# Feeding two weight slots per arriving tile of rows in a two-layer hybrid decoder step

### Which function is being tuned?

```python
def _rmsnorm(x, g):
    return x * rsqrt(mean(x * x, -1) + 1e-6) * g
def _swiglu(x, w_gu, w_down):
    gate, up = split(x @ w_gu, 2)
    return (silu(gate) * up) @ w_down
def _rwkv7_time_mix(h, ...):          # layer 0
    xx = prev - h                     # prev: h shifted by one row
    xr, xw, xk, xv, xa, xg = [h + xx * mu[c] for c in range(6)]
    r = xr @ w_rkv[0]; k = xk @ w_rkv[1]; v = xv @ w_rkv[2]
    ...                               # low-rank decay, gates, 64x64 state per head, group norm
    return o @ w_o
def _short_conv_mix(h, conv0, w_in, conv_w, w_out):   # layer 1
    gate_b, gate_c, xin = split(h @ w_in, 3)
    u = gate_c * xin
    ...                               # conv: 3 taps over rows
    return (gate_b * conv) @ w_out
for i in range(2):
    x = x + 0.5 * _swiglu(_rmsnorm(x, ffn_norm[i, 0]), w_gu[i, 0], w_down[i, 0])
    x = x + mixer_i(_rmsnorm(x, mix_norm[i]))
    x = x + 0.5 * _swiglu(_rmsnorm(x, ffn_norm[i, 1]), w_gu[i, 1], w_down[i, 1])
y = _rmsnorm(x, final_norm)
```

### What does the change do?

A generator `dual(lag)` lays two slots side by side: for each row tile the first slot's six matmuls, and `lag` tiles behind them the second slot's six for an earlier tile. It is used with lag 3 for the first two slots of the key product and of both output products (`wo`, and the convolution's `scout`), and with lag 2 for the first feed-forward. The output products now wait for the weights of both slots before the first matmul. In all four feed-forwards VectorE splits the weights that follow the first slot before it waits for the norm. Two of the norms get an early Ln of one column ahead of the wait for their sum.

```diff
--- before.py
+++ after.py
@@ -105,6 +105,7 @@
         wlo = [at(f"w_lo{i}", [P, BIG * P], F32R) for i in range(2)]
         vec = at("vec", [P, KT, NVEC])
         con = at("con", [P, NCONST])
+        spare = at("spare", [P, 8])
         cin = at("cin", [P, KT * 2 * SEQS])
         shin = at("shin", [P, KT * SEQS])
         stage = at("stage", [P, KT, 2 + 2 * SEQS])
@@ -311,6 +312,8 @@
             pe.matmul(PS[:, 6, :n], con[:, K_ONES:K_ONES + P], acc[:, :n], start=True, stop=True).then_inc(ss_done, 1)
 
         def norm_act(act, norm, n):
+            if norm in (1, 6):
+                act.activation(spare[:, 0:1], con[:, K_ONES:K_ONES + 1], ACT.Ln)
             act.wait_ge(ss_done, norm + 1)
             act.activation(ms[:, :n], PS[:, 6, :n], ACT.Ln, bias=EPS, scale=1.0 / D).then_inc(root_ready, 1)
             act.wait_ge(root_ready, norm + 1)
@@ -332,6 +335,21 @@
             last.then_inc(out_sem, 1)
 
 
+        def dual(lag):
+
+            for step in range(KT + lag):
+                if step < KT:
+                    yield 0, step
+                if step >= lag:
+                    yield 1, step - lag
+
+        def pe_tile(pe, par, banks, k, n, xh, xl, shift=0):
+            for j in range(2):
+                for i, (w, v) in enumerate(passes(whi[par], wlo[par], xh, xl)):
+                    last = pe.matmul(PS[:, banks[j], shift:shift + n], w[:, (2 * k + j) * P:(2 * k + j + 1) * P], v[:, k, :n],
+                                     start=(k == 0 and i == 0), stop=(k == KT - 1 and i == 2))
+            return last
+
         def ffn_pe(pe, f):
             d = FFN[f]
             gu, down, n = stream[f"gu{f}"][0], stream[f"down{f}"][0], d["n"]
@@ -343,9 +361,23 @@
 
             if f in (1, 3):
                 pe.wait_ge(x_new, 8 * (2 if f == 1 else 5) + 6)
-            gu_slot(0, 0, fresh=True)
-            norm_pe(pe, {0: 0, 1: 2, 2: 3, 3: 5}[f], 0, n)
-            gu_slot(0, 1)
+            if f == 0:
+                pe_slot_wait(pe, gu)
+                pe.wait_ge(scaled, d["scaled"] + 2)
+                for par, k in dual(2):
+                    if par == 0:
+                        pe.wait_ge(xlo_ready, 8 * d["ver"] + k + 1)
+                    elif k == 0:
+                        pe_slot_wait(pe, gu + 1)
+                    elif k == KT - 2:
+                        norm_pe(pe, 0, 0, n)
+                    last = pe_tile(pe, par, (2 * par, 2 * par + 1), k, n, xhi, xlo)
+                    if k == KT - 1:
+                        last.then_inc(slot_used, 1)
+            else:
+                gu_slot(0, 0, fresh=True)
+                norm_pe(pe, {0: 0, 1: 2, 2: 3, 3: 5}[f], 0, n)
+                gu_slot(0, 1)
             with pe.Fori(1, FT // 2) as i:
                 for par in range(2):
                     gu_slot(i, par)
@@ -417,11 +449,13 @@
             def gu_slot(i, par, tiles, first=False):
                 s = 2 * i + par
                 if first:
+                    split_dve(dve, gu // 2 + i + 1, par, tiles)
                     norm_dve(dve, {0: 0, 1: 2, 2: 3, 3: 5}[f], n)
                 dve.wait_ge(slot_used, gub + s + 1)
                 dve.tensor_tensor(tmp[0][:, :n], PS[:, 2 * par, :n], rstd[:, :n], ALU.mult).then_inc(gate_scaled, 1)
                 dve.tensor_tensor(tmp[2][:, :n], PS[:, 2 * par + 1, :n], rstd[:, :n], ALU.mult).then_inc(scaled, 1)
-                split_dve(dve, gu // 2 + i + 1, par, tiles)
+                if not first:
+                    split_dve(dve, gu // 2 + i + 1, par, tiles)
                 dve.wait_ge(act_ready, FT * f + s + 1)
                 dve.wait_ge(scaled, d["scaled"] + s + 3)
                 dve.tensor_tensor(tmp[3][:, :n], tmp[1][:, :n], tmp[2][:, :n], ALU.mult).then_inc(h_ready, 1)
@@ -482,21 +516,24 @@
         def project_pe(pe, name, q, n, olo_base):
 
             first = stream[name][0]
-            for s in range(4):
+            pe.wait_ge(scaled, SCALED_BEFORE[name])
+            if name == "wo":
+                pe.wait_ge(mix_evac, MIX_GROUPS - 4)
+            for s in range(2):
                 pe_slot_wait(pe, first + s)
                 pe.wait_ge(x_new, 8 * q + 2 * s - 2)
+            for s, k in dual(3):
                 if s == 0:
-                    pe.wait_ge(scaled, SCALED_BEFORE[name])
-                    if name == "wo":
-                        pe.wait_ge(mix_evac, MIX_GROUPS - 4)
+                    pe.wait_ge(olo_ready, olo_base + k + 1)
+                last = pe_tile(pe, s, (2 * s, 2 * s + 1), k, n, ohi, olo)
+                if k == KT - 1:
+                    last.then_inc(slot_used, 1)
+            for s in range(2, 4):
+                pe_slot_wait(pe, first + s)
+                pe.wait_ge(x_new, 8 * q + 2 * s - 2)
                 banks = ((2 * s) % 4, (2 * s + 1) % 4)
                 for k in range(KT):
-                    if s == 0:
-                        pe.wait_ge(olo_ready, olo_base + k + 1)
-                    for j in range(2):
-                        for i, (w, v) in enumerate(passes(whi[s % 2], wlo[s % 2], ohi, olo)):
-                            last = pe.matmul(PS[:, banks[j], :n], w[:, (2 * k + j) * P:(2 * k + j + 1) * P], v[:, k, :n],
-                                             start=(k == 0 and i == 0), stop=(k == KT - 1 and i == 2))
+                    last = pe_tile(pe, s % 2, banks, k, n, ohi, olo)
                 last.then_inc(slot_used, 1)
 
         SCALED_BEFORE = {"wo": 2 + FT, "scout": 2 + 3 * FT + 12}
@@ -831,8 +868,18 @@
                                                  start=(n == 0 and i == 0), stop=(n == len(inner) - 1 and i == 2))
                     last.then_inc(mix_out, 1)
 
-            for s in range(4):
-                project(s, XK, s == 0, s == 3, PAD)
+            pe_slot_wait(pe, MIXB)
+            banks = [open_group(), open_group()]
+            for par, k in dual(3):
+                if par == 0:
+                    pe.wait_ge(xlo_ready, 8 * XK + k + 1)
+                elif k == 0:
+                    pe_slot_wait(pe, MIXB + 1)
+                last = pe_tile(pe, par, (banks[par], banks[par] + 1), k, T, xhi, xlo, PAD)
+                if k == KT - 1:
+                    last.then_inc(mix_out, 1)
+            for s in range(2, 4):
+                project(s, XK, False, s == 3, PAD)
             lora_inner(4, XW)
             for p in range(PAIRS):
                 pe.wait_ge(kk_sq, p + 1)
```

### What does the profiler show before the change?

How to read it: one execution, slowest core, us unless ns; L and a number is a source line. 1 busy time by engine, 2 the same in 40 slices (tenths; PEclk the granted TensorE clock), 3 DMA queues, 4 the chain that set the end, 5 groups by cost and what they waited for, 6 DMA issues and landing times.

```text
span 1480.1 us, 28445 instructions
## 1 busy us (share of the span) xinstructions
PE 1402.2 (95%) x11742; PEld 1359.1 (92%) x11742; DVE 853.8 (58%) x1275; ACT 584.7 (40%) x754; POOL 22.8 (2%) x36
## 2 busy tenths in 40 slices
PE   4999999697799999899999999999999999999997
PEld 4999999586689996699999999999999999999997
DVE  4555544776868254665555455555546766555543
ACT  5333333476344331354333334433333235433332
POOL 0000000300000000200000000000000000000000
PEclk9999999898799797799999999999999999999999
DMA  4433334232135111034433444443444444434342
GB/s 193 151 140 138 137 131 155 86 116 85 60 84 187 36 48 53 29 131 154 142 142 126 147 162 150 154 142 124 139 157 149 147 143 140 167 143 142 128 155 96
DMA packets 44219, 188.97 MB, mean 128 GB/s; under 512 B 15888, under 2 KB 17296, under 8 KB 28016
## 3 DMA queue, kind: packets, MB, share of 16 engines
q1 hardware_dynamic: 44144, 187.89, 36.9%
HBM read 182.65 MB, written 5.22 MB: 127 GB/s over the span
## 4 chain that ended last, share of the span: by engine, by line
PE 87%; DVE 5%; ACT 4%; issue 2%; POOL 1%; DMA 1%; SPq 0%; ACTq 0%; DVEq 0%
PE psum L330 46%; PE psum L362 21%; PE psum L804 5%; PE psum L498 4%; ACT w_hi L243 2%; PE psum L1032 1%; DVE w_lo L248 1%; PE psum L983 1%; PE psum L1052 1%; PE psum L830 1%; PE psum L1001 1%; PE psum L958 1%; PE psum L876 1%; DMA w_raw<-in_gu 1%; PE psum L1048 1%
## 5 line engine op out<-in xcount | busy, mean ns | idle before, releaser
L330 PE MATMUL psum<-x_hi,w_hi 128*128 128x322 f32 (+2 forms) x1600 | 501.4, 313 | 23.5 <-DVE x_lo L295 17.8
L248 DVE TENSOR_TENSOR w_lo<-w_raw,w_hi 128x2048 fp32r<-128x2048 f32 (+1 forms) x188 | 388.2, 2065 | 226.3 <-ACT w_hi L243 225.9
L243 ACT ACTIVATE w_hi<-w_raw 128x2048 fp32r<-128x2048 f32 (+1 forms) x188 | 325.8, 1733 | 459.3 <-PE psum L330 227.2
L330 PE MATMUL psum<-x_lo,w_hi 128*128 128x322 f32 (+2 forms) x1600 | 500.8, 313 | 0.0
L330 PE MATMUL psum<-x_hi,w_lo 128*128 128x322 f32 (+2 forms) x1600 | 499.4, 312 | 0.0
L330 PEld LDWEIGHTS psum<-x_hi,w_hi 128*128 128x128 f32 x1600 | 302.2, 189 | 26.4 <-issue 22.7
L330 PEld LDWEIGHTS psum<-x_hi,w_lo 128*128 128x128 f32 x1600 | 302.9, 189 | 0.0
L330 PEld LDWEIGHTS psum<-x_lo,w_hi 128*128 128x128 f32 x1600 | 302.7, 189 | 0.3
L362 PE MATMUL psum<-h_hi,w_hi 128*128 128x322 f32 (+2 forms) x704 | 219.5, 312 | 0.0
L362 PE MATMUL psum<-h_lo,w_hi 128*128 128x322 f32 (+2 forms) x704 | 219.4, 312 | 0.0
L362 PE MATMUL psum<-h_hi,w_lo 128*128 128x322 f32 (+2 forms) x704 | 219.2, 311 | 0.0
(11 more groups left out here) (200 smaller groups left out, 1394.2 us busy)
## 6 DMA issues: line engine op xcount, KB each, us to landing
w_raw<-in_gu SPq DMA_DIRECT2D x88, 1024.0 KB, 4.7
w_raw<-in_down SPq DMA_DIRECT2D x64, 704.0 KB, 4.1
w_raw<-in_mix SPq DMA_DIRECT2D x16, 1024.0 KB, 4.7
w_raw<-in_scin SPq DMA_DIRECT2D x12, 1024.0 KB, 4.8
w_raw<-in_wo SPq DMA_DIRECT2D x4, 1024.0 KB, 5.5
w_raw<-in_scout SPq DMA_DIRECT2D x4, 1024.0 KB, 4.7
s<-in_wkv SPq DMA_DIRECT2D x8, 256.0 KB, 3.4
out_wkvs<-s SPq DMA_DIRECT2D x8, 256.0 KB, 2.0
```

The costliest lines, as they stand in the source:

```text
L243: act.activation(whi[par][:, :tiles * P], raw[par][:, :tiles * P], ACT.Copy).then_inc(hi_ready, 1)
L248: dve.tensor_tensor(wlo[par][:, :n], raw[par][:, :n], whi[par][:, :n].bitcast(F32), ALU.subtract).then_inc(lo_ready, 1)
L330: last = pe.matmul(PS[:, banks[j], :n], w[:, (2 * k + j) * P:(2 * k + j + 1) * P], v[:, k, :n], start=(k == 0 and i == 0), stop=(k == KT - ...
```

### What were the times without the change?

| what | value |
|---|---|
| time, median of 3 | 1481.89 us (1480.38 to 1483.07) |
| the profiled execution: its time, its span | 1481.93 us, 1480.1 us |
| PE busy | 1402.2 us (95%) |
| DVE busy | 853.8 us (58%) |
| ACT busy | 584.7 us (40%) |
| chain that ended last | PE 87%, DVE 5%, ACT 4%, issue 2% |
| the convolution's output product in that chain | from 1207.40 us, 28.29 us, 192 matmuls of line 498 |

### Did it help?

The edit cost 0.61% of the run time.

The changed kernel took 1491.15 us (median of 7 runs, 1488.35 to 1494.58) against 1481.78 us for the kernel before (median of 7, 1478.19 to 1483.18): a ratio of 1.0061, 95% interval 1.0046 to 1.0075, 9.4 us slower. The profiled execution took 1491.15 us, its span is 1489.4 us (before 1480.1), and TensorE was busy for 1403.9 us (94%).

The account below looks back on a forecast made before the run. TensorE was taken to bound the kernel wherever the change acts, so only its waits count: -3.4 - 1.2 + 4.4 + 3.0 + 1.2 + 0.3 = +4.3 us, giving 1486.2 us, range 1482.0 to 1489.5.

Parts of the forecast that it names:

- The later start of the convolution output: Convolution output: its first matmul, at 1207.40 before, now waits for second-slot weights split at 1210.42; +3.0 us.
- The gap before the third slot: Both output products: first slot ends 3.5 us ahead, third slot needs about 5.7 us; 2.2 us uncovered in each, +4.4.
- The step that failed: Whole kernel: the sum of waits removed and added, -3.4 - 1.2 + 4.4 + 3.0 + 1.2 + 0.3 = +4.3 us.
- Splitting before the norm: Feed-forwards: frees three of five waits on the split of next weights, about 1.15 us each; -3.4 us.
- The key product: Key product: only 1.7 us of waiting comes after the first tile, of which perhaps 1.2 us is recovered.
- The first feed-forward: First feed-forward: norm's chain of about 6.5 us after first slot's end meets only about 3 us of cover; +1.2.
- The early Ln: At the norms: the early Ln finds a table that was already loaded during the wait; +0.3 us.

### Why was the prediction right in direction and wrong in size?

The forecast was 4.3 us slower, the sum of waits removed and waits added; measured were 9.4 us. The main cause of these is the feeding of two slots at the two output products, `wo` and the convolution's. With these two put back alone the kernel took 1479.44 us against 1482.72 us for the kernel before on the same chip, 3.3 us faster. There was hardly anything to win there, because the only wait that the trace of the kernel before lists for the matmuls of these products (its line 498) is one of 1.3 us, ahead of the convolution's first. Two kinds of waits were added. Each of them was followed by TensorE at about half its clock, and that was nearly half of the loss (6.4 of 13.8 us in the traces).

- **The later start of the convolution output** (both weights waited for first) was forecast at +3.0 us and measured 3.4: a wait of 4.7 us where 1.3 had been. Right.
- **The gap before the third slot** (the first slot's end comes only four row tiles ahead of the second's, too little to take two results and split the next weights) was forecast at 2.2 us in each product and measured 2.0. Right: the split of 2.3 us stands between the first result and the second, and the third slot needs both.
- **The step that failed** is the sum itself, which priced a wait at its own length. It left out the matmuls behind a wait. After the 4.7 us TensorE ran 31 matmuls in 7.4 us at a granted clock of 0.58, where the kernel before ran 51 at 1.00; after each gap of 2.0 us about 12 matmuls started 0.27 instead of 0.15 us apart. In the stages this comes to 10.1 - 3.4 - 2.0 = 4.7 us in the convolution and 3.7 - 2.0 = 1.7 us at `wo`, 6.4 us beside 7.4 us of waits. The kernel before already showed such a stretch, since its `wo` product, which follows a mixer stage with many pauses of TensorE, began at 0.54 from 610 to 617 us; the forecast made no use of it. The 6.4 us are more than the 5.1 us by which the sum fell short, because the trace of the changed kernel also took 2.1 us less from the key product to `wo`. The forecast had no term for that, and its cause stays open: five kernels that are alike up to there took 292.0 to 296.1 us for it.
- **That the idle time is the cause of the slow clock** was shown in two ways. With the second slot's weights waited for only at its own first matmul, the convolution was 6.4 us shorter, 3.4 of wait and 3.0 of clock, and the kernel by its ratio only 2.2 us over the kernel before. With matmuls that nobody reads in the gaps, the clock stayed at 1.00 in the profiled execution and the kernel was 5.2 us over by its ratio, where the changed kernel was 9.0, though it did more work. It is not the laying of slots side by side: with one slot after the other and only the early wait kept, the start was slow as well (0.79).
- **The gains** were about as forecast. Splitting before the norm gave 1.3, 1.4 and 0.2 us in the last three feed-forwards (forecast 3.4 in all, at 1.15 us for each wait; the waits in the trace of the kernel before were 1.04, 1.12 and 1.03). Why the last gave so little isn't settled: its wait is gone, but its matmuls run at 148.58 / 1008 = 0.1474 us instead of 140.53 / 960 = 0.1464. The key product gained 0.9 (forecast 1.2).
- **The first feed-forward** lost 1.4 us (forecast 1.2, for a norm chain that is no longer covered). That the sizes agree is luck. TensorE waits 3.2 us for that chain, where it had waited 0.9 us for weights, and then runs at 0.57 from 38 to 42 us, which the forecast left out. Against it, the first two slots became 1.4 us shorter (17.1 instead of 18.5 us, some 0.5 us of it because 12 matmuls at their start were slow instead of 16), where the forecast saw 0.2 us of waits and counted no gain. **The early Ln** cost 0.1 us at the first of its two norms, where the sum had been ready before the table load ended, and nothing at the last, where the table load had run during the wait before, too.

On the clock the Trainium skill says, in "TensorE: Matmul & The Clock Gate", section "Part 1: The HAM clock gate", that "the default state is throttled, and activity releases the throttle", with 1.2 and 2.4 GHz as the two levels, and that the number of slow matmuls differs from run to run. The traces agree: 0.27 against 0.15 us from matmul to matmul, idle time ahead of each slow stretch, and from 609 to 616 us a clock of 0.57 in the changed kernel but 0.77 in the one with its gaps filled, which is alike up to there.

### What carries over to other kernels?

Interleave two streams only where the consumer waits between arrivals. Here the product with 1.7 us of such waits gained 0.9 us. The two with none lost 3.7 us each (the convolution's with the early wait for both weights taken out), because bringing two ends close together takes away the cover for what follows the first; the early wait cost the convolution's 6.4 us more. Price a new wait of TensorE not only by its length but also by the matmuls behind it, read from a place in the same trace where TensorE restarts after a pause.

### What did the runs show of the hardware?

A gap of only 2.0 us in otherwise dense matmuls was followed, in both output products, by about 12 matmuls at half clock (about 1.5 us lost). In the changed kernel the clock fell only after the gap was over, from the fourth or fifth matmul on (gap's end 1228.74, slow from 1229.6). With the early wait put back, the same gap in the convolution output ended at 1223.04, and the matmuls were slow from the first or second on (the third started 0.27 us after the second). The gap of 1.3 us at the start of the convolution output of the kernel before was followed by 51 matmuls in 7.4 us at 1.00, and one of 1.6 us in the convolution input of the same kernel, ended at 1134.35, by 49 in 7.4 us, also at 1.00.
